# A routed mixture of experts after an attention and retention layer: expert 0's rows turned by one-hot products, the first products' waits and the routing steps put in another order

## The chip, the cores and the metric

The kernel runs on one core of a Trainium2 chip. The metric is the time of one execution in microseconds (us), as the device reports it; lower is better. TensorE (PE) multiplies, VectorE (DVE) and ScalarE (ACT) work elementwise, GpSimd (POOL) does small elementwise work and starts indirect DMAs (gathers and scatters of rows), and SyncE (SP) starts the weight loads. The engines run on their own and wait for each other through semaphores.

## The reference

One layer works on 512 tokens of width 1024: RMS norm, one projection, attention and retention heads, an output projection added to x. Then each token picks one of 4 expert groups and 2 of the 4 experts in it; 16 gated MLPs of width 512 (each with 1024x512 gate and up weights and 512x1024 down weights, all float32) are weighted and added, and a last RMS norm follows.

```python
def hierarchical_moe(h, rg_w, rg_b, re_w, re_b, w_gate, w_up, w_down):
    hf = h.astype(jnp.float32)
    p_group = jax.nn.softmax(hf @ rg_w.astype(jnp.float32) + rg_b.astype(jnp.float32), axis=-1)
    g_prob, g_idx = lax.top_k(p_group, 1)
    e_logits = (hf @ re_w.astype(jnp.float32) + re_b.astype(jnp.float32)).reshape(
        -1, N_GROUPS, EXPERTS_PER_GROUP)
    sel = jnp.take_along_axis(e_logits, g_idx[:, :, None], axis=1)[:, 0]
    top_p, top_i = lax.top_k(jax.nn.softmax(sel, axis=-1), TOP_K_IN_GROUP)
    w = g_prob * top_p / jnp.sum(top_p, axis=-1, keepdims=True)
    ids = g_idx * EXPERTS_PER_GROUP + top_i
    combine = jnp.einsum('tk,tke->te', w, jax.nn.one_hot(ids, N_EXPERTS, dtype=jnp.float32))
    out = jnp.zeros(hf.shape, jnp.float32)
    for e in range(N_EXPERTS):
        y = (jax.nn.silu(h @ w_gate[e]) * (h @ w_up[e])) @ w_down[e]
        out = out + combine[:, e:e + 1] * y.astype(jnp.float32)
    return out

def hybrid_layer(...):
    ...
    x = x + (mix @ w_out).astype(x.dtype)
    h2 = rms_norm(x, norm2_g).reshape(B * S, -1)
    y = hierarchical_moe(h2, rg_w, rg_b, re_w, re_b, w_gate, w_up, w_down)
    return x + y.reshape(B, S, -1).astype(x.dtype)
```

## The kernel before, in words

**Stages.** The 512 tokens are four tiles of 128 (T = 4). The first stage, up to about 235 us, is the dense part: weight blocks g = 0 to 14 (N1 = 15), of which 11 to 14 are the output projection. The second is the experts, 16 of them, in blocks of 1024x512-element halves: six blocks (1 MB each) for every expert, two of gate, two of up, two of down. The text calls the block products of this stage 0, 1, 2 and so on; products 0 and 1 are expert 0's gate, 2 and 3 its up, 4 and 5 expert 1's gate, 6 and 7 expert 0's down, and so on (`step` on PE). One product is 12 matmuls: float32 is split in a high and a low part, and `triple` multiplies high by high, high by low and low by high.

**Splitting.** A block lands in one of 12 slots of the arena (RING2). ACT writes its high part (`split`, hi_ring, L894), DVE the low part (lo_ring, L1305). Both rings hold three blocks, so ACT may split block n only when product n-3 is done. Blocks 0 and 1 are split in four pieces of 512 columns each (`split_piece`, L704 on ACT, L1000 on DVE).

**Loads.** SP issues block loads in order; a load waits until its slot's last user has been split (lo_done), and some of the first 12 wait for other users of the arena: load 8 for expert 0's gather (`rows_in[0]`).

**Routing.** `norm2(t)` on DVE writes tile t of the normed rows h2, POOL stores it to DRAM (h2_dram). `logits` on PE gives 20 logits for each token; `gate` on DVE finds each token's two experts (pair_hot, pair_any); bf16 products of pair_any with a triangle give each token's rank within its expert (rank_ready); `find_ranks` and `mark` on DVE make one-hot rows of the ranks (at_rank), POOL makes the records of token numbers (index_records, L558), and `list_fields` on PE multiplies the two into the lists: which token sits in row r of expert e. DVE copies them to `meta` (L1322, lists_ready), and POOL then gathers the rows of experts 0 and 1 (L575). A second set of `list_fields` products carries the tokens' weights (weights_set, weights_made, info_made). The four tiles' routing is in two parts, tiles 0 and 1 (EARLY) and tiles 2 and 3.

**First products.** PE waits for expert 0's gather, transposes its 128 rows in 8 blocks (`turn`, L1502), ACT and DVE split them (L899, L1015; x_hi, x_lo), and product 0 starts. Between, PE runs 21 `keep_clock` products (L1510) whose result nobody reads. The rows of expert 1 are transposed between products 2 and 3 (`turn_rows(1)`), those of expert e+2 in step e.

**Flags.** DVE counts for every expert how many tokens it got, how many quarters of 128 rows that is (quarters, by which POOL shortens its later gathers and scatters), places of the records (slot_idx), and flags for lists longer than 128, with running sums (over_set). All of that (L1354 to L1379) stands before DVE's split of block 3, and ACT waits for over_set before its first silu (L937), which makes room in PSUM for the rest.

**Order.** Nothing schedules this code; each engine runs its instructions as written, in order.

## Time and profile before

| | us |
|---|---|
| median of 3 runs | 552.17 (551.52 to 552.62) |
| the profiled execution, its own time | 552.4 |
| its span in the trace | 550.6 |
| PE busy in the span | 536.9 |
| DVE busy | 421.3 |
| ACT busy | 353.3 |
| mean granted TensorE clock | 0.996 |

The span is measured from the first to the last record; the profiled execution's own time is 1.8 us longer than its span. The trace gives for each instruction its start, its duration, and what ended the idle time before it. The chain of waits is followed back from the last instruction, so its rows are those that set the end. PE's rows overlap by a fraction of a microsecond, because matmuls are pipelined: from start to start a 128x512 product of this kernel takes 0.23 us.

### The profile page before, as it was taken

How to read it: one execution, taken by the hardware profiler on the slowest of the kernel's cores; microseconds unless marked ns; L12 is line 12 of the kernel's file. 1: busy time of each engine (PE TensorE's matmuls, PEld its weight loads, DVE VectorE, ACT ScalarE, POOL GpSimd, SP SyncE). 2: the span in 40 equal slices, each digit the busy share in tenths (PEclk: the TensorE clock that was granted, in tenths of full speed). 3: DMA queues.
4: the chain of work that ended last, by engine and by line, in shares of the span. 5: the costliest groups of instructions: out<-in, count | busy, mean ns of one | idle time of the engine just before them, and what ended most of it. 6: DMA issues, size and time to landing. Idle time of an engine off the chain costs nothing.

```text
span 550.6 us, 7873 instructions
## 1 busy us (share of the span) xinstructions
PE 536.9 (98%) x2662; PEld 438.5 (80%) x2663; DVE 421.3 (77%) x580; ACT 353.3 (64%) x470; POOL 91.3 (17%) x113
## 2 busy tenths in 40 slices
PE   7999999999999999999999999999999999999995
PEld 5988777777877888877788888888888888888883
DVE  5654599554864753588989898988989898988986
ACT  5563654780326253355778978788778978788745
POOL 3260000000000000031412222022212222110420
PEclk9999999999999999999999999999999999999998
DMA  8999122323020237639999999999999999999796
GB/s 322 371 283 401 42 71 77 76 79 77 0 77 0 78 114 251 234 138 313 349 380 373 379 394 382 367 371 376 392 352 374 375 390 373 376 390 393 251 208 212
DMA packets 63821, 144.03 MB, mean 262 GB/s; under 512 B 3833, under 2 KB 13361, under 8 KB 63665
## 3 DMA queue, kind: packets, MB, share of 16 engines
q1 hardware_dynamic: 56528, 120.24, 61.4%
q0 software_dynamic: 7120, 22.90, 13.7%
q10 hardware_dynamic: 144, 0.52, 0.3%
q8 instruction: 15, 0.25, 0.2%
q14 instruction: 14, 0.11, 0.1%
HBM read 132.77 MB, written 14.30 MB: 267 GB/s over the span
## 4 chain that ended last, share of the span: by engine, by line
PE 88%; DVE 5%; ACT 2%; DMA 2%; issue 1%; POOL 0%; DVEq 0%; POOLq 0%
PE ps L1495 25%; PE ps L1497 24%; PE ps L1496 24%; PE ps L1502 7%; PE ps L1646 2%; PE ps L1632 2%; PE ps L1608 1%; PE ps L1578 1%; PE ps L1673 1%; DMA arena<-h_dram,meta 1%; DMA arena<-norm_g 1%; DVE lo_ring L1305 1%; DVE act_lo L1015 1%; PE ps L1896 1%; DVE res L1474 0%
## 5 line engine op out<-in xcount | busy, mean ns | idle before, releaser
L1305 DVE TENSOR_TENSOR lo_ring<-arena,hi_ring 128x2048 fp32r<-128x2048 f32 x94 | 213.8, 2288 | 26.9 <-ACT hi_ring L894 26.8
L1495 PE MATMUL ps<-hi_ring,act_hi 128*128 128x512 f32 x576 | 229.8, 399 | 1.5 <-DVE lo_ring L1305 1.1
L1497 PE MATMUL ps<-hi_ring,act_lo 128*128 128x512 f32 x576 | 224.9, 390 | 0.0
L1496 PE MATMUL ps<-lo_ring,act_hi 128*128 128x512 f32 x576 | 224.4, 390 | 0.0
L894 ACT ACTIVATE hi_ring<-arena 128x2048 fp32r<-128x2048 f32 x94 | 180.2, 1917 | 28.1 <-PE ps L1497 28.1
L1495 PEld LDWEIGHTS ps<-hi_ring,act_hi 128*128 128x128 f32 x576 | 108.3, 188 | 23.5 <-issue 2.4
L1497 PEld LDWEIGHTS ps<-hi_ring,act_lo 128*128 128x128 f32 x576 | 108.1, 188 | 23.3
L1496 PEld LDWEIGHTS ps<-lo_ring,act_hi 128*128 128x128 f32 x576 | 108.4, 188 | 20.9
L1005 DVE SCALAR_TENSOR_TENSOR lo_ring<-arena,over,hi_ring 128x512 fp32r<-128x512 f32 x40 | 29.2, 747 | 29.4 <-ACT hi_ring L708 29.2
L1015 DVE TENSOR_TENSOR act_lo<-ps,act_hi 128x512 fp32r<-128x512 f32 x56 | 36.7, 683 | 7.6 <-ACT act_hi L742 5.6
L600 POOL DMA_INDIRECT arena<-h_dram,gather_idx x14 | 34.7, 2478 | 24.0 <-issue 24.0
L1502 PE MATMUL ps<-keep,arena 128*128 128x128 f32 x268 | 36.9, 279 | 1.6 <-DMA arena<-h_dram,meta 1.2
L1502 PEld LDWEIGHTS ps<-keep,arena 128*128 128x128 f32 x268 | 30.7, 143 | 6.6 <-issue 1.9
L606 POOL DMA_INDIRECT y_dram<-y,row_info x14 | 13.2, 943 | 98.5 <-issue 98.5
L708 ACT ACTIVATE hi_ring<-arena,over 128x512 fp32r<-128x512 f32 x40 | 27.5, 718 | 0.4 <-DVE over L1035 0.4
L554 POOL DMA_DIRECT2D arena<-norm_g x1 | 0.6, 556 | 153.4 <-PE ps L1502 153.4
L1495 PE MATMUL ps<-act_hi,hi_ring 128*128 128x256 f32 (+1 forms) x64 | 22.0, 343 | 0.5 <-DVE act_lo L1015 0.5
L914 ACT ACTIVATE act_hi<-ps 128x512 fp32r<-128x512 f32 x15 | 9.0, 599 | 19.8 <-PE ps L1502 19.8
L1496 PE MATMUL ps<-act_lo,hi_ring 128*128 128x256 f32 (+1 forms) x64 | 21.5, 336 | 0.0
L1497 PE MATMUL ps<-act_hi,lo_ring 128*128 128x256 f32 (+1 forms) x64 | 21.5, 336 | 0.0
L929 ACT ACTIVATE y<-ps,row_info 128x512 f32<-128x512 f32 x28 | 19.0, 680 | 3.1 <-PE ps L1497 3.1
L1294 DVE TENSOR_TENSOR res<-res,ps 128x512 f32<-128x512 f32 x8 | 5.5, 687 | 18.6 <-PE ps L1497 18.6
(237 smaller groups left out, 523.0 us busy)
## 6 DMA issues: line engine op xcount, KB each, us to landing
arena<-w_gate SPq DMA_DIRECT2D x32, 1024.0 KB, 16.6
arena<-w_up SPq DMA_DIRECT2D x32, 1024.0 KB, 17.6
arena<-w_down SPq DMA_DIRECT2D x32, 1024.0 KB, 15.2
arena<-w_in SPq DMA_DIRECT2D x16, 512.0 KB, 7.2
y_dram<-arena POOLq DMA_DIRECT2D x8, 512.0 KB, 11.2
res<-y_dram POOLq DMA_DIRECT2D x8, 512.0 KB, 9.8
arena<-w_in SPq DMA_DIRECT2D x2, 1024.0 KB, 10.9
arena<-w_out SPq DMA_DIRECT2D x4, 512.0 KB, 6.5
```

What stands on the lines that cost most here:

```text
L600: by_length(e, lambda n: pool.indirect_dma_start(x_rows[b][0:n, :], None, h2_dram, bass.IndirectOffsetOnAxis(ap=gather_idx[0:n, b:b + 1], ...
L606: by_length(e, lambda n: pool.indirect_dma_start(y_dram, bass.IndirectOffsetOnAxis(ap=row_info[0:n, 4 * b + 1:4 * b + 2], axis=0), y[0:n, ...
L708: ins = nc.scalar.activation(dst, src, ACT.Copy, scale=gain)
L894: nc.scalar.activation(hi(N1 + n12), raw(n12), ACT.Copy).then_inc(hi_done, 1)
L929: nc.scalar.activation(y_buf[b][:, a * 512:(a + 1) * 512], ps[:, 2 + a, :], ACT.Copy, scale=row_info[:, 4 * b + 2:4 * b + 3].bitcast(F32)) ...
L1005: ins = nc.vector.scalar_tensor_tensor(dst, src, gain, src_hi.bitcast(F32), ALU.mult, ALU.subtract)
L1015: nc.vector.tensor_tensor(dst, ps[:, bank, :].rearrange("p (k s) -> p k s", k=4), src_hi.bitcast(F32), ALU.subtract).then_inc(done, 1)
L1305: nc.vector.tensor_tensor(lo(N1 + n12), raw(n12), hi(N1 + n12).bitcast(F32), ALU.subtract).then_inc(lo_done, 1)
L1495: nc.tensor.matmul(dst, a_hi, b_hi, start=start, stop=False)
L1496: nc.tensor.matmul(dst, a_hi, b_lo, start=False, stop=False)
L1497: return nc.tensor.matmul(dst, a_lo, b_hi, start=False, stop=stop)
L1502: ins = nc.tensor.transpose(ps[:, bank, i * P:(i + 1) * P], blk, ident)
```

## The change

Expert 0's rows are no longer gathered. DVE makes for each tile t a 128x128 one-hot matrix (`first_hot`) of the tokens' ranks in expert 0's list (`find_first`), and PE multiplies the h2 tile, block by block, with it (`first_rows`, L1827): the sum over the four tiles is expert 0's rows, already turned, in the PSUM banks where the transposes stood before. For that the four h2 tiles get four places (`h2_home`), two of them in the arena's slots 9 and 10, so loads 9 and 10 wait for these products (x_turned); load 8 waits for the last store of h2.

Gathers of experts 1, 2 and 3 are issued whole (`gather_whole`), from `meta` itself. The keep_clock products in this place are gone. Product 0 no longer waits for lo_done. The list products stand behind product 0, the weights' list products behind product 1. On DVE lists_ready comes after the weights; the sums of the gate go to POOL; quarters, slots and flags go into the steps of experts 0 and 1 (`set_lengths`, `set_slots`, `set_flags`, `sum_flags`). POOL copies the row numbers of experts 0 and 1 (`copy_info`) before gather 3. The buffers y0 and y1 change places.

```diff
+        h2_home = [region(O_BIAS, D), region(O_BIAS + D, D), x_rows[1], x_rows[0]]
+        first_hot = region(O_BIAS + 2 * D, T * P).rearrange("p (t s) -> p t s", t=T)
...
@@ SP, loads of the first ring @@
-                if n == RING2 - 4:
-                    sp.wait_ge(rows_in[0], 16)
+                if n == O_BIAS // GRAN - 1:
+                    sp.wait_ge(h2_out[T - 1], 16)
+                elif n == O_BIAS // GRAN:
+                    sp.wait_ge(x_turned, 1)
+                elif n == O_BIAS // GRAN + 1:
+                    sp.wait_ge(x_turned, 2)
...
@@ POOL @@
+            pool_done(nc.gpsimd.tensor_tensor(diff.rearrange("p t g j -> p (t g j)"), route[:, 704:768], route[:, 640:704], ALU.subtract))
+            pool_done(nc.gpsimd.tensor_tensor(diff, diff, lg[:, :, 1:, :], ALU.mult))
...
+            for n in (8, 4, 2):
+                pool_done(nc.gpsimd.tensor_tensor(folded[:, :, 0:n], folded[:, :, 0:n], folded[:, :, n:2 * n], ALU.add))
+            nc.gpsimd.tensor_tensor(route[:, 864:868].unsqueeze(2), folded[:, :, 0:1], folded[:, :, 1:2], ALU.add).then_inc(gate_d, 1)
...
+            pool.wait_ge(x_turned, 2)
...
+            gather_whole(1)
+            gather_whole(2)
             pool.dma_start(gain2, bass.AP(final_g.tensor, 0, [[0, P], [1, D]])).then_inc(gain_in, 16)
...
+            pool.wait_ge(info_made, 1)
+            for e in range(2):
+                copy_info(e, e)
+            pool.wait_ge(x_turned, 4)
+            gather_whole(3)
...
@@ ACT @@
             split(2, 2, 16)
-            rows_hi(0, 1)
+            nc.scalar.activation(stat[:, 46:47], eps[:, 0:1], ACT.Exp)
+            rows_hi(0, 1, (0,))
+            act.wait_ge(gate_d, 1)
+            nc.scalar.activation(route[:, 848:868], route[:, 848:868], ACT.Exp).then_inc(gate_e, 1)
+            rows_hi(0, 1, (1,))
+            nc.scalar.activation(stat[:, 47:48], eps[:, 0:1], ACT.Silu)
             split(3, 3, 16)
-            act.wait_ge(over_set, 1)
...
@@ DVE @@
+            def find_first(t0, t1, ahead):
+
+                last = t1 == T
+                step_done(nc.vector.tensor_scalar(miss[:, t0:t1], standing[:, t0:t1, 0, 0], 2.0, 2.0 * S, ALU.is_ge, ALU.mult))
+                dve.wait_ge(rank_ready, 2 if last else 1)
+                step_done(nc.vector.tensor_tensor(first_rank[:, t0:t1], ahead, miss[:, t0:t1], ALU.add))
+                for t in range(t0, t1):
+                    nc.vector.tensor_scalar(first_hot[:, t, :], order, first_rank[:, t:t + 1], None,
+                                            ALU.is_equal).then_inc(first_hot_set, 1)
...
@@ DVE, step @@
                 for c in range(PER_E):
                     split(e * PER_E + 4 + c, (4 + PER_E * b + c) % RING2)
+                    if first and c == 0 and b == 0:
+                        rows_lo(1, 3)
+                    if first and c == 4 and b == 0:
+                        set_slots()
+                    if first and c == 5 and b == 0:
+                        set_flags()
+                    if first and c == 0 and b:
+                        sum_flags((1, 2, 4))
+                    if first and c == 2 and b:
+                        sum_flags((8, 16, 32))
...
@@ PE @@
+            def first_rows(t, a):
+
+                pe.wait_ge(h2_ready, t + 1)
+                pe.wait_ge(first_hot_set, t + 1)
+                for i in range(4):
+                    ins = nc.tensor.matmul(ps[:, 4 + a, i * P:(i + 1) * P], h2_home[t][:, row_cols(a, i)],
+                                           first_hot[:, t, :], start=(t == 0 and i == 0), stop=(t == T - 1 and i == 3),
+                                           skip_group_check=True)
+                return ins
...
-            keep_clock(21, 0)
...
+                if k0 or not first:
+                    pe.wait_ge(lo_done, n + (split_value(N1 + n12 + RING2) - n12 - RING2))
```

PE before, from the last list products to product 0 (L1510 is keep_clock, L1760 list_fields, L1502 the transposes, L1495 the first matmul of a product):

```order
L1760 MATMUL ps<-act_lo 128x32 [waits onehot_ready,index_ready]
L1760 MATMUL ps<-act_lo 128x32
L1760 MATMUL ps<-act_lo 128x32 [waits onehot_ready]
L1760 MATMUL ps<-act_lo 128x32
L1510 MATMUL ps<-hi_ring 128x512 x21
L1502 MATMUL ps<-keep,arena 128x128 [waits rows_in0]
L1502 MATMUL ps<-keep,arena 128x128 x7
L1760 MATMUL ps<-act_lo 128x32 [waits weights_set]
L1760 MATMUL ps<-act_lo 128x32 x7
L1495 MATMUL ps<-hi_ring,act_hi 128x512 [waits lo_done,x_lo]
```

The same place after (L1847 the last rank product, L1827 first_rows, L1839 list_fields, L1559 to L1561 a product, L1566 the transposes of expert 1):

```order
L1847 MATMUL ps<-y_69,count_w 128x16
L1827 MATMUL ps<-arena 128x128 [waits first_hot_set,h2_ready]
L1827 MATMUL ps<-arena 128x128 x3
...
L1559 MATMUL ps<-hi_ring,act_hi 128x512 [waits x_lo]
...
L1839 MATMUL ps<-act_lo 128x32 [waits onehot_ready,index_ready]
...
L1559 MATMUL ps<-hi_ring,act_hi 128x512 [waits lo_done,x_lo]
...
L1839 MATMUL ps<-act_lo 128x32 [waits weights_set]
...
L1559 MATMUL ps<-hi_ring,act_hi 128x512 [waits lo_done]
...
L1566 MATMUL ps<-keep,arena 128x128 [waits x_lo,rows_in1]
```

Five groups of four L1827 matmuls stand between the rank products and product 0; the lists moved behind product 0, and PE's next wait for a gather is that for expert 1's rows.

DVE before, from the second find_ranks to the weights (L1233 and L1235 find_ranks, L1238 mark, L1322 the lists' copy with lists_ready, L1000 pieces of block 1, L1340 to L1347 the weights):

```order
L1233 TENSOR_TENSOR y_68<-y_68,ps 128x2x32 [waits hot_ready,rank_ready]
L1235 TENSOR_REDUCE y_68<-y_68 128x2x2 [waits dve_step]
L1238 TENSOR_TENSOR act_lo<-keep,y_68 128x2x128 [waits dve_step]
L1238 TENSOR_TENSOR act_lo<-keep,y_68 128x2x128
L1322 TENSOR_SCALAR meta<-ps 128x16x2 [waits lists_made]
...
L1000 TENSOR_TENSOR lo_ring<-arena,hi_ring 128x512 [waits hi_done] x4
...
L1340 TENSOR_REDUCE y_68<-y_68 128x4 [waits gate_e]
```

And after (L1282 first_hot, L1269 and L1271 find_ranks, L1286 mark, L1051 the low parts of expert 0's rows, L1036 pieces of block 1, L1386 the weights, L1391 the lists' copy):

```order
L1282 TENSOR_SCALAR arena<-keep,y_69 128x128 [waits dve_step]
L1282 TENSOR_SCALAR arena<-keep,y_69 128x128
L1269 TENSOR_TENSOR y_69<-y_69,ps 128x2x32 [waits hot_ready,rank_ready]
...
L1286 TENSOR_TENSOR act_lo<-keep,y_69 128x2x128 x3
...
L1051 TENSOR_TENSOR act_lo<-ps,act_hi 128x512 [waits x_hi]
L1036 TENSOR_TENSOR lo_ring<-arena,hi_ring 128x512 [waits hi_done] x2
...
L1379 TENSOR_REDUCE y_69<-y_69 128x4 [waits gate_e]
...
L1391 TENSOR_SCALAR meta<-ps 128x16x2 [waits lists_made]
```

The copy of the lists, which POOL's gathers wait for, stood right behind the marks and now stands behind the pieces of block 1, both halves of expert 0's rows and the weights.

## Rows read from the trace of the kernel before

**Rows 1.** Busy time by engine in 270 to 290 us: us, PE, PEld, DVE, ACT, POOL, clock, DMA share, GB/s.

```profile
270.00:290.00 20.00, 20.00 (x96) 16.70 (x95) 18.10 (x12) 16.61 (x16) 5.86 (x5) 1.00 1.04 376
```

**Rows 2.** The chain that ended last, in order of time: start us, us, what.

```profile
242.95 0.20 DVE meta L1322
...
243.22 0.81 issue
244.03 4.90 DMA arena<-h_dram,meta
248.97 0.67 PE ps L1502 x4
...
258.10 1.91 ACT hi_ring L894
...
261.81 2.29 DVE lo_ring L1305
```

**Rows 3.** PE's instructions: start us, us, line, out<-in, count, idle before and who ended it.

```profile
249.82 1.04 PE L1760 MATMUL ps<-act_lo 128*128 128x32 f32 x8
251.04 0.49 PE L1495 MATMUL ps<-hi_ring,act_hi 128*128 128x512 f32 x1 [0.18 <-DVE act_lo L1015]
...
259.34 1.04 PE L1502 MATMUL ps<-keep,arena 128*128 128x128 f32 x8
...
264.24 0.47 PE L1495 MATMUL ps<-hi_ring,act_hi 128*128 128x512 f32 x1 [1.13 <-DVE lo_ring L1305]
...
284.71 0.60 PE L1502 MATMUL ps<-keep,hid 128*128 128x128 f32 x4
...
542.11 1.99 PE L1920 MATMUL ps<-res,keep 128*128 128x512 f32 x4
```

**Rows 4.** DVE's instructions, in the same columns.

```profile
241.20 0.21 DVE L1233 TENSOR_TENSOR y<-y,ps 128x64 f32<-128x64 f32 x1
...
241.70 0.76 DVE L1238 TENSOR_TENSOR act_lo<-keep,y 128x256 fp32r<-128x256 f32 x2
...
244.00 2.48 DVE L1000 TENSOR_TENSOR lo_ring<-arena,hi_ring 128x512 fp32r<-128x512 f32 x4
...
246.60 0.17 DVE L1334 TENSOR_SCALAR y<-y 128x16 f32<-128x16 f32 x1
...
247.32 0.16 DVE L1340 TENSOR_REDUCE y<-y 128x4 f32<-128x16 f32 x1
...
248.52 0.62 DVE L1347 TENSOR_TENSOR act_lo<-y,act_hi 128x128 fp32r<-128x128 f32 x2
...
253.80 0.28 DVE L1357 TENSOR_TENSOR y<-y,keep 128x128 f32<-128x128 f32 x1
...
257.38 0.19 DVE L1379 CAST over<-y 128x48 int32<-128x48 f32 x1
...
283.69 0.68 DVE L1388 TENSOR_TENSOR hid<-silu_g,ps 128x512 f32<-128x512 f32 x1
```

**Rows 5.** Gathers L575 (direct from meta, x2): DMA from issue to landing.

```profile
DMA to landing us min/median/max: 4.9/5.6/6.4
```

**Rows 6.** Gathers L600 (later experts, x14), the same view.

```profile
DMA to landing us min/median/max: 8.1/8.7/9.8
```

**Rows 7.** POOL's instructions, in the columns of the third group.

```profile
256.33 1.04 POOL L600 DMA_INDIRECT arena<-h_dram,gather_idx  x1 [2.19 <-issue]
...
262.33 2.60 POOL L600 DMA_INDIRECT arena<-h_dram,gather_idx  x1 [1.64 <-issue]
```

**Rows 8.** SP's queue: weight loads issued, in the same columns.

```profile
248.95 0.92 SPq L451 DMA_DIRECT2D arena<-w_up  x2
```

**Rows 9.** The chain in the retention stage: two records for each float32 matmul of 128x128.

```profile
132.31 2.23 PE ps L1646 x20
```

**Rows 10.** Busy time in two stretches behind PE's end, in the columns of the first group.

```profile
546.00:547.00 1.00, 0.00 (x0) 0.00 (x0) 0.96 (x3) 0.00 (x0) 0.00 (x0) 0.88 0.70 283
547.00:548.00 1.00, 0.00 (x0) 0.00 (x0) 0.58 (x1) 0.00 (x0) 0.00 (x0) 0.50 0.96 389
```

More of the change, by code:

```diff
@@ L1379, in _, with set_lengths @@
-            nc.vector.tensor_copy(over[:, UNITS + 1:2 * UNITS + 1], flags[cur]).then_inc(over_set, 1)
-            def step(b, e, last=False):
+            def set_lengths():
+                step_done(nc.vector.tensor_scalar(quarters, count, float(QUARTER), None, ALU.is_gt))
+                for i in (2, 3):
+                    step_done(nc.vector.scalar_tensor_tensor(quarters, count, float(QUARTER * i), quarters,
+                                                             ALU.is_gt, ALU.add))
+                nc.vector.tensor_copy(meta_v[:, :, 3:4], quarters.unsqueeze(2)).then_inc(lengths_made, 1)
@@ new lines, in _, with set_flags, sum_flags @@
+            flags = [r(64 * i, UNITS) for i in range(2)]
+            def set_flags():
+                for i in range(1, S // P):
+                    ins = nc.vector.tensor_scalar(flags[0][:, (i - 1) * E:i * E], count, float(P * i), None, ALU.is_gt)
+                step_done(ins)
+                nc.vector.tensor_copy(over[:, 0:UNITS], flags[0])
+                step_done(nc.vector.memset(over[:, UNITS:UNITS + 1], 0))
+            def sum_flags(shifts):
+                for shift in shifts:
+                    cur = (shift.bit_length() - 1) % 2
+                    a, b = flags[cur], flags[1 - cur]
+                    nc.vector.tensor_copy(b[:, 0:shift], a[:, 0:shift])
+                    step_done(nc.vector.tensor_tensor(b[:, shift:], a[:, shift:], a[:, 0:UNITS - shift], ALU.add))
@@ L1383, in step @@
+            def step(b, e, last=False, first=False):
                 for c in range(PER_E):
                     split(e * PER_E + 4 + c, (4 + PER_E * b + c) % RING2)
+                    if first and c == 0 and b == 0:
[8 more added lines that the diff above has]
+                        sum_flags((8, 16, 32))
+                        nc.vector.tensor_copy(over[:, UNITS + 1:2 * UNITS + 1], flags[0]).then_inc(over_set, 1)
@@ L1390, in step @@
                         row_lo(hid_t[1], 6, hid_t[0], hid_hi, e + 1, hid_lo)
+                        if first and b == 0:
+                            set_lengths()
                     if c == 3 and not last:
                         rows_lo(b, e * 2 + 5)
-            split(3, 3)
-            rows_lo(1, 3)
-            with dve.Fori(0, E // 2 - 1) as q:
+            for e in range(2):
+                step(e, e, first=True)
+            with dve.Fori(1, E // 2 - 1) as q:
                 for b in range(2):
@@ L1763, in list_fields @@
                 return ins
-            pe.wait_ge(index_ready, 2)
-            pe.wait_ge(onehot_ready, 1)
-            list_fields(7, 0, 0, True, False)
-            keep_clock(6, 0)
             pe.wait_ge(pair_ready, 2)
@@ L1791, in turn_rows, with product @@
                          ).then_inc(x_turned, 1)
-            def product(bank, acts, k0, n, n12, start, stop):
-                pe.wait_ge(lo_done, n + (split_value(N1 + n12 + RING2) - n12 - RING2))
+            def product(bank, acts, k0, n, n12, start, stop, first=False):
+                if k0 or not first:
+                    pe.wait_ge(lo_done, n + (split_value(N1 + n12 + RING2) - n12 - RING2))
                 for k in range(4):
```

189 lines of the change are left out of this document (90 added, 99 removed).

## The prediction

> **What bounds the kernel now.** I read the busy times by stretch first, then the chain of waits, then each engine's rows around the start of the experts. In the expert stage PE is busy all of 270 to 290 us at the full clock, while DVE is busy 18.10 of the 20 us [rows 1]. So from about 268 us to the end every microsecond by which PE's stream of products starts sooner is a microsecond of the kernel, unless DVE, with 1.9 us of 20 to spare, falls behind. Before that PE is not the bound. The chain there goes through the copy of the lists at 242.95, POOL's issue, the gather of expert 0's rows, landing 4.90 us after 244.03, and the transposes at 248.97 [rows 2]. Product 0 starts at 251.04, product 3's transposes at 259.34, and product 4 at 264.24 after a wait of 1.13 us for DVE's split of block 4 [rows 3]. That split is late since ACT began its part at 258.10, behind the flags [rows 2]. From product 4 on nothing holds PE. The start of product 4 is therefore what I follow: 264.24 before.
>
> **Product 0.** The rank products end near 241.20, where DVE takes them [rows 4]. What precedes them keeps its length to some 0.1 us: DVE gains find_first and two one-hot matrices and loses the first mark, PE's first one-hot products lie where keep_clock stood. Behind them PE has five groups of four 128x128 float32 products. The nearest row is the retention stage's: 20 records, two for each matmul, in 2.23 us, 0.223 us a matmul [rows 9], so 0.89 us a group and 4.5 us for five. DVE's one-hots for tiles 2 and 3 are ready at about 241.9 and are not waited for, since the first of the five groups is of tile 1. ACT and DVE split the first half at 243.9 (three groups), and need 1.4 us for it (transposes' end at 249.64 to product 0 at 251.04 [rows 2, 3]), 245.3. PE is done at 241.2 + 4.5 = 245.7: **product 0 starts at 245.7, 5.3 us sooner**. That it doesn't wait for lo_done is worth nothing by itself: block 0 was split long ago, and block 1's pieces are only needed by product 1.
>
> **The lists come later.** What does not get sooner is the gather of expert 1, between products 2 and 3. The lists' products now follow product 0, and DVE's copy follows much more. DVE in order: one-hots to 241.9, ranks 0.5 (241.20 to 241.70), four marks at 0.38 each 1.5 [rows 4], so 243.9; the first half's low part at 245.3; two of the pieces (2.48 us for four [rows 4]) to 246.5; the second half, turned at 245.7, ready at 247.1; two pieces to 248.3; the weights' chain, 1.8 us (247.32 to 248.52 + 0.62) [rows 4], to 250.1; the copy 0.2, so 250.3. PE's list products (PE free at 248.5, about 1.0 us [rows 3]) are done at 249.5 and don't hold it. Before, the copy was done at 243.15. From there to POOL's issue it is 0.87 us [rows 2]: **gather 1 is issued at 251.2**. POOL's new chain of seven small operations feeds only the exponentials, which aren't needed before 248.3; were it 2 us late, the copy would be some 1 us late. The copies of row numbers ahead of gather 3 and the exchange of y0 and y1 cost nothing I can find.
>
> **How long gather 1 takes** decides the result. The two that met an idle DMA system, or the first of the loads, landed after 4.9 and 6.4 us [rows 5], the fourteen later ones, among the weight loads, after 8.1 to 9.8 us, median 8.7 [rows 6]. Loads 8 and on were held until 248.95 by expert 0's gather [rows 8]; now load 8 waits for the last store of h2 and loads 9 and 10 for PE's one-hot products, so weights flow from about 244 us, six loads of them before gather 1. I take 8.3 us, which the first of the fourteen took (issued at 256.33, some 7 us after the loads began): **it lands at 259.5**.
>
> DVE's state matters for the issue as well: POOL's part took 1.04 us when DVE ran its small flag operations, and 2.60 us at 262.33, while DVE subtracted whole blocks [rows 7]. Gather 1 will be issued just as DVE subtracts block 2. The Trainium skill (SBUF — State Buffer, section SBUF: two separate sides) says that descriptors for POOL's DMAs are held up while DVE occupies the port pair it shares with GpSimd. The two rows fit it, though their row counts differ too; by it gather 1 would land about 1 us later, at 260.5, and the kernel would end about 1 us later than my sum.
>
> **Product 4.** Three products took 8.3 us (251.04 to 259.34 [rows 3]), 2.77 each. Product 0 ends at 248.5, lists 249.5, product 1 at 252.2, weights' lists 253.2, product 2 at 256.0. There PE stands until 259.5, 3.5 us, with no keep_clock left. Transposes and product 3 took 3.8 us (259.34 to 264.24 less 1.13); the split of block 4 isn't late any more, as it needs only product 1 and the flags are gone from its front. Product 4 starts at 259.5 + 3.7 = 263.2: **1.0 us sooner** is left of 5.3.
>
> **The flags.** The small operations from 253.80 to 257.57 (3.8 us) and the quarters from 246.60 to 247.32 and a last one (0.8 us) [rows 4], 4.6 us of DVE, were in front of product 4, where they delayed block 4 only. Now they stand in steps 0 and 1, between block splits, where DVE is nearly full. Before the second silu product of DVE (283.69, done at 284.37; PE takes it at 284.71 [rows 3, 4], a margin of 0.3 us) go the quarters 0.8, slots 1.1, flags 0.6 and half the sums 0.9, 3.4 us. DVE's idle time from 269 to 284 is 1.9 / 20 of it, 1.4 us [rows 1]. So PE waits 3.4 - 1.4 - 0.3 = 1.7 us there; as ACT's share of that idle time shifts a little with PE I take 1.5. Bounds: 0.9, if PE's earlier short waits give DVE room, and 2.2, if the second sums (1.3 us in step 1) find no room either. PE never gives this back.
>
> **Sum.** -1.0 + 1.5 = +0.5 us. The profiled execution took 552.4 us for a span of 550.6; its sum is 552.9, and against the median of the runs (552.17) it is **552.7 us**. The end of the kernel, weights included, moves with PE: the last loads are far ahead of their use, so I charge nothing there.
>
> **Rivals.**
> (1) Gather 1 is quick, faster. If few loads are in front of it, it lands after 4.9 to 6.4 us, 1.9 to 3.4 us sooner than I take; at 4.9 us PE doesn't stand at all longer than 0.1 us. Sum -1.4 to -2.9, 549.3 to 550.8. For it: PE's one-hot products hold loads 9 and 10 back a little. Against: all fourteen gathers among loads took over 8 us [rows 6]. With DVE's stalls smaller than I make them (0.9, and none in a kind case) the same side is reached with 8.3 us: down to -1.0.
> (2) The clock falls, slower. PE ends at 544.10, and in 546 to 547 us its granted clock is 0.88, then 0.50, the lower level of 1.2 GHz [rows 3, 10]: it fell under 2.8 us after the last product. The wait for gather 1 is 3.5 us, with nothing in it; before, filler stood in front of such a wait. It decides from a wait of about 2.8 us. At 1.2 GHz each product takes 2.7 us more; I charge one half to one product, 1.4 to 2.7 us, as no row shows the way back up: sum +1.9 to +3.2, 554.1 to 555.4. The Trainium skill (TensorE: Matmul & The Clock Gate, section HAM oscillation — how this bites in real kernels) reports kernels whose waits for DMAs throttle PE again and again; here it would be once. This is a rule by which the change loses.
> (3) The change doesn't bring product 0 forward, as float32 products or POOL's chain are dearer than their rows: if first_rows took twice as long, product 0 came at 250 and gather 1, behind the same DVE order, about 4 us later: the sum is +4.5 us, 556.7. Against: the retention row is the same shape and type.
>
> **How the numbers follow.** Chances: my sum, gather after 7.7 to 9 us, 0.40; quick gather or hardly a stall of DVE 0.25; clock fall or descriptors held up 0.30; dearer products 0.05. Range: from 550.2 (landing 6.4 us, DVE stall 0.9, -2.0 with rounding) to 554.9, which takes in the landing after 9.8 us (+2.0, 554.2) and most of the clock case. A run can tell about 0.2%, 1.1 us, from no change. Faster by more than that 0.25, within it 0.40, slower 0.35.
>
> **What would show it.** Product 0 near 245.7, the lists' copy near 250.3, gather 1 landing near 259.5 and PE idle for about 3.5 us before the transposes of expert 1 with granted clock 1.00; product 4 near 263.2 and then short waits of PE for DVE, 1 to 2 us in all, until about 292. Wrong, if the gather lands before 257, if clock 0.5 shows up around 259 to 263, or if PE has no wait for DVE in steps 0 and 1.

## The result: slower by 0.4%

The changed kernel took 555.11 us (median of 10 runs, 554.09 to 558.91) against 552.35 us before, with the same number of runs beside it. The ratio is 1.0043, 95% interval 1.0026 to 1.0061: slower by more than the 0.2% that a run can tell, where I held "no change" the likeliest. Against the 552.17 us of the prediction the ratio makes 554.5, inside the range of 550.2 to 554.9; the plain median lies 0.2 us above it. The profiled execution took 554.35 us for a span of 552.6 (before: 552.4 and 550.6), so the span grew by 2.0 us. It is one of the shorter of the ten; the rest of the difference between the medians isn't in this trace. Both kernels also have longer executions at a lower mean clock (of 74 of the kernel before, run beside the experiments, 50 took 551.39 to 552.78 us at 0.994 or more, and 24 took 553.40 to 556.95 us at 0.993 or less), and of the ten runs of each kernel that are compared here, the shorter ones, five of the changed and seven of the other, have medians of 554.35 and 552.17 us, 2.2 us apart and close to the 2.0 us of the traces.

PE's instructions of the changed kernel (start, duration, line, out<-in, count, idle before and who ended it), which answer to [rows 3]:

```profile
245.62 0.48 PE L1559 MATMUL ps<-hi_ring,act_hi 128*128 128x512 f32 x1
...
259.98 1.09 PE L1566 MATMUL ps<-keep,arena 128*128 128x128 f32 x8 [4.06 <-DMA arena<-h_dram,meta]
260.83 0.48 PE L1559 MATMUL ps<-hi_ring,act_hi 128*128 128x512 f32 x1
...
262.33 0.63 PE L1560 MATMUL ps<-lo_ring,act_hi 128*128 128x512 f32 x1
...
265.25 0.39 PE L1559 MATMUL ps<-hi_ring,act_hi 128*128 128x512 f32 x1
...
286.52 0.66 PE L1566 MATMUL ps<-keep,hid 128*128 128x128 f32 x4 [0.64 <-DVE hid L1450]
...
304.31 0.60 PE L1566 MATMUL ps<-keep,hid 128*128 128x128 f32 x4
```

Product 0 starts 5.4 us sooner. All of it is gone at the transposes of expert 1's rows (259.98, 0.6 us later than before), product 4 is 1.0 us late (265.25, before 264.24), the second turned hidden block (PE's four transposes of expert 1's hidden rows, 286.52) 1.8 us (before 284.71), the third 1.9 us. The chain that ended last shows why the transposes are late, as in [rows 2]:

```profile
250.18 0.04 DVE meta L1391
...
250.38 0.81 issue
251.19 8.76 DMA arena<-h_dram,meta
```

Busy time by engine, with PE first and the granted clock third from the end, answers to [rows 1]:

```profile
259.00:260.00 1.00, 0.02 (x1) 0.02 (x1) 0.00 (x0) 0.00 (x0) 0.00 (x0) 1.00 1.02 393
...
261.00:262.00 1.00, 1.00 (x5) 0.77 (x4) 0.69 (x2) 1.00 (x3) 0.65 (x1) 0.62 1.03 408
262.00:263.00 1.00, 1.00 (x4) 0.81 (x3) 0.60 (x1) 1.00 (x1) 0.41 (x1) 0.50 1.03 408
263.00:264.00 1.00, 1.00 (x3) 0.76 (x3) 0.41 (x1) 0.56 (x1) 0.00 (x0) 0.50 1.01 395
264.00:265.00 1.00, 1.00 (x4) 0.81 (x3) 1.00 (x1) 0.00 (x0) 0.00 (x0) 0.67 1.03 391
...
270.00:290.00 20.00, 19.36 (x92) 15.77 (x91) 19.52 (x38) 15.99 (x15) 5.96 (x4) 1.00 1.02 374
```

The clock is still 1.00 while PE stands in the wait of 4.06 us, and falls to 0.50 (1.2 GHz) at about 261.2 us (0.62 as the mean of 261 to 262), 1.3 us after PE has begun again; the matmuls of product 3 then start 0.43 us apart instead of 0.23. Later DVE is busy 19.52 of 20 us, where it was 18.10.

This trace has a second stretch at 0.50 that the one of the kernel before hasn't:

```profile
9.00:10.00 1.00, 1.00 (x6) 0.71 (x5) 0.90 (x2) 0.58 (x1) 0.00 (x0) 0.50 1.02 406
```

It lies in the first stage, from about 8.7 to 12 us, and costs nothing: the product at 14.17 us before starts at 14.19. So a mean clock (0.990 here, 0.996 before) doesn't tell what a fall costs, and one has to know where it lies.

### The profile page after: what moved, and what is told of

It is laid out like the page before. It is cut to its first block, busy times and chain, and to the rows that moved or that the text cites. A ratio compares the mean times of both kernels' runs of the same rounds, so it can differ in the third digit from the quotient of the medians.

```text
span 552.6 us, 7898 instructions
## 1 busy us (share of the span) xinstructions
PE 535.9 (97%) x2685; PEld 439.6 (80%) x2686; DVE 421.8 (76%) x584; ACT 353.5 (64%) x471; POOL 95.9 (17%) x117
## 4 chain that ended last, share of the span: by engine, by line
PE 85%; DVE 7%; DMA 2%; ACT 2%; issue 2%; POOL 0%; POOLq 0%; DVEq 0%; ACTq 0%
PE ps L1559 24%; PE ps L1561 23%; PE ps L1560 23%; PE ps L1566 7%; DVE lo_ring L1353 2%; PE ps L1710 2%; PE ps L1696 2%; DMA arena<-h_dram,meta 2%; PE ps L1672 1%; PE ps L1642 1%; PE ps L1737 1%; DMA arena<-norm_g 1%; DVE act_lo L1051 1%; PE ps L1967 1%; PE ps L1827 1%
## 5 line engine op out<-in xcount | busy, mean ns | idle before, releaser
L1559 PE MATMUL ps<-hi_ring,act_hi 128*128 128x512 f32 x576 | 230.4, 400 | 0.2 <-DVE act_lo L1204 0.2
L1561 PE MATMUL ps<-hi_ring,act_lo 128*128 128x512 f32 x576 | 225.6, 392 | 0.0
L1561 PEld LDWEIGHTS ps<-hi_ring,act_lo 128*128 128x128 f32 x576 | 108.4, 188 | 23.4
L1559 PEld LDWEIGHTS ps<-hi_ring,act_hi 128*128 128x128 f32 x576 | 108.7, 189 | 22.0 <-issue 1.0
L1051 DVE TENSOR_TENSOR act_lo<-ps,act_hi 128x512 fp32r<-128x512 f32 x56 | 36.8, 684 | 10.6 <-ACT act_hi L776 5.6
L1566 PE MATMUL ps<-keep,arena 128*128 128x128 f32 x260 | 35.8, 278 | 5.0 <-DMA arena<-h_dram,meta 4.1
L1566 PEld LDWEIGHTS ps<-keep,arena 128*128 128x128 f32 x260 | 29.6, 142 | 9.8 <-DMA arena<-h_dram,meta 4.5
L630 POOL DMA_INDIRECT arena<-h_dram,gather_idx x12 | 31.4, 2615 | 20.3 <-issue 20.3
L636 POOL DMA_INDIRECT y_dram<-y,row_info x14 | 15.0, 1074 | 95.3 <-issue 95.3
L929 ACT ACTIVATE act_hi<-ps 128x512 fp32r<-128x512 f32 x32 | 17.3, 593 | 10.1 <-PE ps L1566 6.0
L1559 PE MATMUL ps<-act_hi,hi_ring 128*128 128x256 f32 (+1 forms) x64 | 22.1, 345 | 0.1
L1561 PE MATMUL ps<-act_hi,lo_ring 128*128 128x256 f32 (+1 forms) x64 | 21.5, 336 | 0.0
L944 ACT ACTIVATE act_hi<-ps 128x512 fp32r<-128x512 f32 x15 | 9.0, 601 | 19.4 <-PE ps L1566 19.4
```

What stands on the lines that cost most here:

```text
L630: by_length(e, lambda n: pool.indirect_dma_start(x_rows[b][0:n, :], None, h2_dram, bass.IndirectOffsetOnAxis(ap=gather_idx[0:n, b:b + 1], ...
L929: nc.scalar.activation(xt[b][0][:, 4 * a:4 * a + 4, :], ps[:, 4 + a, :].rearrange("p (k s) -> p k s", k=4), ACT.Copy).then_inc(x_hi, 1)
L1051: nc.vector.tensor_tensor(dst, ps[:, bank, :].rearrange("p (k s) -> p k s", k=4), src_hi.bitcast(F32), ALU.subtract).then_inc(done, 1)
L1559: nc.tensor.matmul(dst, a_hi, b_hi, start=start, stop=False)
L1561: return nc.tensor.matmul(dst, a_lo, b_hi, start=False, stop=stop)
L1566: ins = nc.tensor.transpose(ps[:, bank, i * P:(i + 1) * P], blk, ident)
```

## The experiments

Two points of PE's stream tell most: the start of product 4 and the start of the third turned hidden block, both read as in the first block of rows above. All times are us; the kernel before, run beside them, took 552.36 to 552.54.

| kernel | median | ratio to before, 95% | product 4 | third turned block | from one to the other |
|---|---|---|---|---|---|
| before | 552.35 | | 264.24 | 302.40 | 38.16 |
| changed | 555.11 | 1.0026 to 1.0061 | 265.25 | 304.31 | 39.06 |
| 1 filler in the wait | 553.88 | 1.0007 to 1.0041 | 264.09 | 303.54 | 39.45 |
| 2 lists early | 549.62 | 0.9924 to 0.9968 | 259.95 | 299.40 | 39.45 |
| 3 loads held | 555.20 | 1.0023 to 1.0064 | 260.45 | 299.89 | 39.44 |
| 4 before, no filler | 555.76 | 1.0036 to 1.0075 | 267.63 | 305.85 | 38.22 |
| 5 changed, no extras | 554.15 | 1.0015 to 1.0043 | 265.85 | 303.93 | 38.08 |
| 6 lists early, sums late | 549.41 | 0.9921 to 0.9956 | 260.00 | 299.43 | 39.43 |
| 7 lists early, no extras | 548.42 | 0.9913 to 0.9958 | 259.92 | 298.19 | 38.27 |
| 8 DVE held, first try | 555.39 | 1.0028 to 1.0066 | 266.71 | 305.72 | 39.01 |
| 9 sums behind low part | 549.65 | 0.9910 to 0.9953 | 260.15 | 299.58 | 39.43 |
| 10 flags there too | 549.81 | 0.9928 to 0.9968 | 259.57 | 299.27 | 39.70 |
| 11 DVE held | 552.55 | 0.9973 to 1.0005 | 263.11 | 302.54 | 39.43 |

The third turned hidden block of the kernel before:

```profile
302.40 0.60 PE L1502 MATMUL ps<-keep,hid 128*128 128x128 f32 x4
```

### 1. Is it the clock? Filler in the wait

```diff
                 if first:
+                    for _ in range(14):
+                        nc.tensor.matmul(ps[:, 2, :], act_hi[:, 0:P], act_hi[:, 0:SEG], start=True, stop=True)
                     turn_rows(1, 16, 2)
```

> The changed kernel with 14 filler matmuls (128x512, bfloat16, their results never read) on PE between the second set of lists' products and the wait for expert 1's rows; nothing else differs. They fill about 3.2 us of the 4.06 us that PE stands there. Clock theory: the fall of the granted clock to 0.50 at 261.4 to 264.7 us costs some 9 matmul groups 1.6 us. With the wait filled the clock stays at 1.00, product 4 starts at 263.6 instead of 265.25, and the kernel takes 1.6 us less than the changed one: 553.5 against its 555.1. Rival, landing theory: the time is lost by the late landing of the gather alone and the clock is a passenger (as DVE's split or the products' own inputs would hold product 4 anyway): product 4 stays near 265 and the kernel within 0.4 us of 555.1.

PE's instructions with the filler:

```profile
255.82 3.33 PE L1897 MATMUL ps<-act_hi 128*128 128x512 f32 x14
260.41 1.09 PE L1566 MATMUL ps<-keep,arena 128*128 128x128 f32 x8 [1.25 <-DMA arena<-h_dram,meta]
...
264.09 0.39 PE L1559 MATMUL ps<-hi_ring,act_hi 128*128 128x512 f32 x1
```

The clock stays at 1.00 in every stretch from 256 to 290 us. The transposes begin 0.43 us later than in the changed kernel (the gather took 9.16 us here), and product 4 still begins 1.16 us sooner: at product 4 the fall costs 0.43 + 1.16 = 1.6 us, as expected. Of this some 0.4 us are given back behind it, since the distance to the third turned block is 39.45 us here and 39.06 in the changed kernel. That block comes 0.77 us sooner, the profiled execution takes 0.4 us less, and the median is 1.2 us lower, but the changed kernel's ten runs hold more of the long ones. The landing theory falls: with an even later landing product 4 is sooner. The clock isn't the whole of the loss, though: at 1.00 all through, this kernel is still slower than the one before (1.0007 to 1.0041), with the third turned block 1.14 us later.

### 2. Is it the order of the lists?

```diff
                 first_rows(3, a).then_inc(x_turned, 1)
+                if a == 0:
+                    pe.wait_ge(index_ready, 4)
+                    for t in range(T):
+                        pe.wait_ge(onehot_ready, t + 1)
+                        ins = list_fields(7, 0, t, t == 0, t == T - 1)
+                    ins.then_inc(lists_made, 1)
...
             rows_lo(0, 1, (0,))
+            dve.wait_ge(lists_made, 1)
+            nc.vector.tensor_scalar(meta_v[:, :, 0:2], ps[:, 7, 0:2 * E].rearrange("p (e f) -> p e f", f=2), float(NO_ROW),
+                                    None, ALU.add).then_inc(lists_ready, 1)
             for piece in range(2):
```

The same lines are taken out behind product 0 and ahead of `split(2, 2)`.

> The changed kernel with the lists' products moved ahead: PE makes them between the one-hot products of the last tile's first half and those of the second half, and DVE copies the lists right after the first half of expert 0's low part, ahead of its first two pieces. Nothing is left out. Lists theory (my prediction's: what eats the gain is that expert 1's gather is issued at 250.4 to 251.2): the copy moves from 250.02 to about 246.3, the issue to about 247, product 0 comes about 1 us later (246.6). The gather lands at 254.5 to 255.7 if it takes 7.5 to 8.8 us, PE stands for less than 0.5 us, the clock stays at 1.00, product 4 starts at 259.5 to 260.5, and the kernel takes 549 to 550 us, 5 us less than the changed one and 2.5 to 3.5 us less than the one before. Rival, DMA theory: the landing is set by the loads in front of it and not by its issue; it lands at 259 to 260 again, product 4 at 264 to 265, and the kernel stays within 1 us of 555.1.

POOL's first gather, and PE's transposes and product 4:

```profile
247.89 1.12 POOL L603 DMA_INDIRECT arena<-h_dram,meta  x1 [3.45 <-PE ps L1827]
```

```profile
256.33 1.03 PE L1566 MATMUL ps<-keep,arena 128*128 128x128 f32 x8
...
259.95 0.39 PE L1559 MATMUL ps<-hi_ring,act_hi 128*128 128x512 f32 x1
```

With nothing left out, this beats both kernels: 549.62 us, 2.7 less than before and 5.5 less than the changed one. DVE's copy is at 245.60, and the gather, 3.3 us sooner, isn't waited for. It could go sooner still: now it waits for the last one-hot product, since its target holds the rows of tile 2 (another target wasn't tried). Of the 5.30 us by which product 4 is sooner than in the changed kernel, 3.65 are the transposes' start (256.33 for 259.98), and 1.65 are what run 1 measured for the clock, which stays at 1.00 here. Both moves belong together: in the changed kernel PE's list products, behind product 0, start at 248.43 and take 0.96 us, so DVE's copy alone could have gone only some 0.6 us sooner. The DMA theory falls as far as the issue goes; the next run shows that the loads do lengthen the gather.

### 3. Are the weight loads in the gather's way?

```diff
                     sp.wait_ge(h2_out[T - 1], 16)
+                    sp.wait_ge(rows_in[1], 16)
```

> The changed kernel with SP's weight loads from the eighth of the expert stage on held until expert 1's rows have landed; nothing else differs. Contention theory: the gather takes 8.76 us since weight loads are in front of it in the DMA engines. Alone it takes 4.9 to 6.4 us as expert 0's two gathers did in the kernel before, lands at 256.1 to 257.6, PE stands for at most 1.5 us, the clock stays at 1.00, product 4 starts at 260.7 to 262.2, and the kernel takes 551 to 552.5 us. Descriptor theory: POOL's part took 2.19 us with DVE subtracting whole blocks, against 1.05 us for the third gather of the same form, and that is what is long; then it takes 7.5 us or more with no load beside it, and the time stays at 554 to 555. Third outcome: the loads themselves come too late for products 5 and on, PE waits for weights after 262 us, and what is gained is given back.

The chain, and the waits of the engines in 256 to 535 us (engine and tile, who was waited for: us in total, times, longest):

```profile
251.39 5.34 DMA arena<-h_dram,meta
```

```profile
ACT hi_ring L925 <- DMA arena<-w_gate: 9.0, 9, 1.3
...
ACT hi_ring L925 <- DMA arena<-w_down: 5.8, 9, 0.7
PE ps L1567 <- DVE hid L1451: 3.0, 8, 0.6
```

Busy time by engine: the stretch of the gather and a late one.

```profile
250.00:260.00 10.00, 9.37 (x50) 7.66 (x49) 8.47 (x9) 5.76 (x6) 6.77 (x6) 1.00 0.35 109
...
350.00:370.00 20.00, 19.46 (x93) 16.00 (x92) 17.11 (x12) 16.00 (x14) 3.93 (x4) 1.00 1.04 377
```

Without loads beside it the same gather, with the same 2.19 us of POOL's part, lands after 5.34 us: 3.4 us of the 8.76 are contention, and product 4 comes 4.8 us sooner than in the changed kernel. Nothing of that reaches the end. DMA was busy 0.35 of 250 to 260 us instead of all of it, the stage's DMA share is 1.04 from then on, and from 330 us ACT waits for weights, and PE through DVE. PE's last products, at 545.18, also wait 1.35 us for y_dram; that is a part of the 5.3 us that this kernel loses on the changed one behind the third turned block. The third outcome came, 80 us later than I had thought. It is what makes the loads' early start in the changed kernel right, and holding them wrong.

### 4. Does such a wait lower the clock in the kernel before too?

```diff
             ins.then_inc(lists_made, 1)
-            keep_clock(21, 0)
```

> The kernel before without the 21 filler matmuls that it runs on PE between the lists' products and the transposes of expert 0's rows; nothing else differs. PE then stands for about 5 us there. Clock theory: such a wait with nothing in it lets the granted clock fall to 0.50 shortly after PE has begun again, for some 3 us, as at 261.4 us in the changed kernel; product 4 starts 1.3 to 2 us later than 264.24, unless the wait of 1.13 us for block 4's split takes up a part of it, and the kernel takes 1 to 2 us more, 553.3 to 554.3. Rival: what lowered the clock in the changed kernel was something else there, the clock stays at 1.00 and the time within 0.3 us of 552.3.

PE's transposes, then busy time by engine:

```profile
249.30 1.97 PE L1502 MATMUL ps<-keep,arena 128*128 128x128 f32 x8 [6.03 <-DMA arena<-h_dram,meta]
```

```profile
249.00:250.00 1.00, 0.70 (x4) 0.70 (x5) 0.51 (x2) 0.00 (x0) 0.00 (x0) 0.50 0.68 172
...
256.00:257.00 1.00, 1.00 (x4) 0.80 (x4) 0.89 (x8) 0.00 (x0) 0.00 (x0) 0.75 1.06 410
```

The clock theory holds, and the price is twice what I expected: here the clock is at 0.50 before PE starts, and stays there until 256.5. Transposes, weights' lists and nine matmuls run at half speed, and product 4 is 3.4 us late. The wait for block 4's split (1.11 us) takes up nothing: DVE starts that split at 265.20, where it was 261.81, as late as PE. The rival falls.

### 5 and 7. What do slots, flags and sums cost?

The table calls them the extras.
Both leave out slots, flags and running sums in DVE's steps 0 and 1; run 5 is the changed kernel, run 7 has the lists early.

```diff
-                    if first and c == 4 and b == 0:
-                        set_slots()
-                    if first and c == 5 and b == 0:
-                        set_flags()
-                    if first and c == 0 and b:
-                        sum_flags((1, 2, 4))
                     if first and c == 2 and b:
-                        sum_flags((8, 16, 32))
...
+                        nc.vector.memset(slot_idx[:, :], 0).then_inc(slots_ready, 1)
+                        nc.vector.memset(over[:, 0:2 * UNITS + 1], 0).then_inc(over_set, 1)
```

> The changed kernel without the slots, the flags and their running sums in DVE's steps 0 and 1 (3.6 us of DVE; a copy and two fills, 0.3 us, stand in their place, and the four small operations for the lengths stay). It leaves out the records and flags of lists longer than 128 rows, which these inputs don't have. DVE theory: of the 2.0 us that the changed kernel's span is longer, 0.8 us come from these operations (product 4 is 1.0 us late, the second turned hidden block 1.8 us). Without them PE has no wait of 0.64 us for DVE's silu product, the second turned hidden block comes 20.5 us after product 4 as before (21.3 us with them), and the kernel takes 0.8 us less, 554.3. My prediction's own price for all of them was 1.5 us, by which 553.6. Rival: the extras are free, DVE being held by ACT or PE anyway, and the time stays within 0.3 us of 555.1.

> The kernel with the lists early, and without slots, flags and sums, as in the run with those left out of the changed kernel (it leaves out the records and flags of lists longer than 128 rows). It bounds what a better place for them could give: between product 4 and the second turned hidden block the kernel with the lists early took 21.70 us, the one before 20.47 us. DVE theory: 1.2 us less than 549.6, 548.4. Rival: 0.8 us less as in the changed kernel, since the rest is the clearing of a backlog that has nothing to do with them.

In run 5 the second turned hidden block comes 20.4 us after product 4, and the third 38.08 us after it, 1.0 less than in the changed kernel. PE is busy all of 270 to 290 us again:

```profile
270.00:290.00 20.00, 20.00 (x96) 16.67 (x95) 18.25 (x20) 16.94 (x15) 5.94 (x5) 1.00 1.02 362
```

The median is 1.0 us below the changed kernel's. In run 7 it is 1.2 us below that with the lists early (549.62), and the distance 1.18 us shorter. So they cost PE 1.2 to 1.3 us at the full clock and 0.9 to 1.0 in the changed kernel. The slow clock seems to have given DVE some room: with the same work on DVE the distance is 39.06 and 39.01 us in the two kernels whose clock fell ahead of product 4 (changed, run 8), and 39.43 to 39.45 in the four whose clock didn't (runs 1, 2, 3, 11).

### 6, 9 and 10. A better place for them?

Run 6 moves the first three sums to the last three, behind the silu product; run 9 moves all six behind the low part of the hidden block; run 10 moves the flags there too. All have the lists early. The diff of run 9:

```diff
                         row_lo(hid_t[1], 6, hid_t[0], hid_hi, e + 1, hid_lo)
+                        if first and b:
+                            sum_flags((1, 2, 4, 8, 16, 32))
...
```

> The kernel with the lists early (the second experiment), and the first three of the six running sums moved from ahead of DVE's second silu product to behind it, with the other three; nothing is left out. If the DVE term is set by what stands ahead of that silu product, 0.9 us less there takes away the 0.67 us that PE waits, and the kernel takes 548.9 against 549.6. Rival: the sums then delay the split behind them, PE waits 0.9 us there instead, and the time is the same.

> The kernel with the lists early, and all six running sums behind DVE's second hidden block (its low part) in step 1; nothing is left out. With all six between the silu product and that low part, PE waited 0.40 us for the low part, and the third turned hidden block came at 299.43, as with the lists early alone (299.40); without slots, flags and sums it came at 298.19. If it is only the place ahead of something that PE takes soon which costs, this place gives 0.8 to 1.2 us: third turned hidden block at 298.2 to 298.6, kernel 548.4 to 548.8. Rival, DVE is full: the work of 1.9 us delays the splits behind it instead, PE waits for them, and the time stays at 549.4 to 549.6.

> As the run before this one, with the flags (0.6 us) moved to the same place too, out of step 0. DVE then has 1.9 us of extras in step 0 (lengths and slots) and 2.5 us in step 1 in place of 3.4 and 1.0. Place theory: the second turned hidden block comes 20.5 us after product 4 or less, the same 548.4 or 0.1 less. Full-DVE theory: PE waits for splits in step 1, 549.4 to 549.9.

PE's waits, first of run 6 (sums between silu product and low part), then of run 9 (behind the low part):

```profile
285.49 0.50 PE L1557 MATMUL ps<-hi_ring,act_hi 128*128 128x512 f32 x1 [0.40 <-DVE act_lo L1051]
...
540.31 1.98 PE L1990 MATMUL ps<-res,keep 128*128 128x512 f32 x4 [1.30 <-DMA res<-y_dram]
```

```profile
291.24 0.50 PE L1557 MATMUL ps<-hi_ring,act_hi 128*128 128x512 f32 x1 [0.38 <-DVE lo_ring L1353]
```

The wait of 0.67 us at the silu product goes and comes back elsewhere: from product 4 to the third turned block it is 39.45, 39.43, 39.43 and 39.70 us for four placings. The rival holds each time: DVE is full there (19.57 to 19.62 of 270 to 290 us in all four), and of the four places tried, all in steps 0 and 1, none is cheaper. Steps behind these, and POOL, weren't tried. Run 6's last row shows a second limit: PE is ready for its last products at about 539.0 and waits for the sums that POOL has the DMAs make in memory. In run 9 the same wait is 1.03 us; in the kernel before PE's weight load waits 0.31 us there, in run 10 0.17 us, and in run 2 nothing does. So the chain lies close behind PE and holds it in some executions; a kernel much faster than 549 us may have to shorten it too.

### 8 and 11. Does DVE hold up POOL's gather?

Run 8 released DVE by a semaphore that POOL's queue gave at the issue, and so 0.2 us too soon, so that it made the overlap longer and not shorter; run 11 released it by a small fill behind the gather. The diff is that of run 11.

```diff
             gather_whole(1)
+            nc.gpsimd.memset(gather_idx[:, 0:1], 0).then_inc(pool_step, 1)
             gather_whole(2)
...
+            dve.wait_ge(pool_step, 7)
             split(2, 2)
             split(3, 3)
```

> The changed kernel with DVE's split of block 2 held until POOL has issued expert 1's gather; nothing else differs. Port theory (the Trainium skill, SBUF — State Buffer, section SBUF: two separate sides, says that DVE can hold up the descriptors of POOL's DMAs): POOL's part of the gather, 2.19 us in the changed kernel where DVE subtracts block 2 meanwhile, falls to about 1.05 us as that of the third gather there and of the first with the lists early, the rows land some 1.1 us sooner, at 258.8, the products of expert 1 start 1.1 us sooner, and the kernel takes 1.1 us less, 554.0, or 2.5 us less, 552.6, if the clock stays up with a shorter wait. Queue theory: loads in front of the gather in the DMA engines set the landing; POOL's part is shorter but the rows land at 259.5 to 260 again and the time stays at 555.1. By both, block 2 is split up to 1.2 us later, and product 2 may start up to 1 us later, within the time that PE stands anyway.

> The changed kernel with DVE's splits of blocks 2 and 3 held until POOL's engine has done its part of expert 1's gather, by a small fill that POOL makes right behind it. The earlier try of this released DVE 0.2 us before POOL's part began (250.32 and 250.51), and that part took 3.10 us beside the subtraction; here it should run alone. Port theory: POOL's part takes 1.0 to 1.2 us in place of 2.19, and the rows land 8.76 - 1.1 = 7.7 us after it begins. Queue theory: POOL's part is that short, but the rows land 8.3 us or more after it begins, as the loads in front of it decide. Block 2 is split 2.2 us later than in the changed kernel, so product 2 starts at some 254.5; the time from product 3 on follows the landing, and the kernel takes 555.1, or 554 by the port theory.

POOL's gathers of experts 1 and 2 and DVE's subtractions of whole blocks: of the changed kernel, of run 8 and of run 11.

```profile
250.11 4.47 DVE L1353 TENSOR_TENSOR lo_ring<-arena,hi_ring 128x2048 fp32r<-128x2048 f32 x2
251.19 2.19 POOL L603 DMA_INDIRECT arena<-h_dram,meta  x1 [6.99 <-DVE meta L1391]
253.68 1.79 POOL L603 DMA_INDIRECT arena<-h_dram,meta  x1 [0.30 <-issue]
```

```profile
250.32 4.49 DVE L1354 TENSOR_TENSOR lo_ring<-arena,hi_ring 128x2048 fp32r<-128x2048 f32 x2 [0.79 <-POOLq L607]
250.51 3.10 POOL L603 DMA_INDIRECT arena<-h_dram,meta  x1 [7.00 <-DVE meta L1392]
```

```profile
251.14 1.12 POOL L603 DMA_INDIRECT arena<-h_dram,meta  x1 [6.99 <-DVE meta L1392]
252.27 0.12 POOL L607 MEMSET gather_idx<- 128x1 int32 x1
252.42 4.49 DVE L1354 TENSOR_TENSOR lo_ring<-arena,hi_ring 128x2048 fp32r<-128x2048 f32 x2 [2.25 <-POOL gather_idx L607]
252.57 3.04 POOL L603 DMA_INDIRECT arena<-h_dram,meta  x1 [0.18 <-issue]
```

And PE's two waits in run 11:

```profile
254.77 0.50 PE L1561 MATMUL ps<-hi_ring,act_hi 128*128 128x512 f32 x1 [1.72 <-DVE lo_ring L1354]
...
259.41 1.09 PE L1568 MATMUL ps<-keep,arena 128*128 128x128 f32 x8 [1.60 <-DMA arena<-h_dram,meta]
```

POOL's part of one and the same gather takes 1.12 us with DVE quiet, 2.19 when it begins 1.1 us into DVE's subtraction of block 2, and 3.10 when it begins 0.2 us into it; expert 2's, now 0.15 us into the subtraction, 3.04. One subtraction takes 2.3 us, so the first of each pair ends at about 252.4, 252.6 and 254.7 us, and POOL's parts end 0.9 to 1.1 us behind that (253.38, 253.61, 255.61), although the second subtraction runs by then. So POOL's part looks held until the DVE instruction that runs when it begins is over, and then takes what it takes alone. This agrees with what the Trainium skill says (SBUF — State Buffer, section SBUF: two separate sides): of GpSimd and a DVE operation that needs the shared port pair, the one that starts first keeps the pair for the whole instruction.

Its worth for the landing is less sure. From the start of POOL's part the rows took 8.22 us in run 11, 8.76, 9.16 and 9.31 in the three executions with 2.19 (changed, 1, 5), and 9.77 in run 8. From the end of the part they took 6.57 to 7.12 us in all five, so that most of the hold-up, some 0.8 us of each microsecond, seems to reach the landing. But run 7 had 9.11 us with a part of 1.12, 4 us earlier in the kernel, and one execution each is little against what the loads vary. The 2.6 us that run 11 gains on the changed kernel (552.55, no different from before) come mostly from the clock: PE stands for 3.3 us in all, but in two parts, and the clock stays at 1.00. Product 4 is at 263.11, 2.1 us sooner: 0.6 by the transposes' start (259.41 for 259.98), 1.6 by the clock, the price of run 1 again.

## Why the prediction was right and wrong

**Product 0** at 245.7: measured 245.62. The price of a float32 one-hot group from the retention stage's rows was right.

**The lists late**: copy done at 250.3, measured 250.21 (it starts at 250.02); POOL's part from 251.2, measured 251.19. That this, and not product 0, decides is shown by run 2, where nothing else is moved and 5.5 us come back, 1.6 of them by the clock, which doesn't fall when the wait is gone.

**The gather's landing** after 8.3 us: 8.76. Right in kind, short by 0.46 us; nearer the median of the fourteen, 8.7, than their first, which I took. That loads make it long is shown by run 3 (5.34 us). The hold-up of POOL's part by DVE, which I had named beside this sum and left out of it, was there too, at 1.07 us (2.19 for the 1.12 of run 11); the gather whose 8.3 us I took had a part of 1.04.

**PE stands 3.5 us**: 4.06, 0.46 of it the landing and 0.1 since product 2's end came sooner.

**Product 4 at 263.2, with granted clock 1.00** is the step that failed: 265.25. Of the 2.05 us, 0.5 are the later landing (transposes at 259.98 for 259.5) and 1.6 the clock, which run 1 measured alone. The sum put the clock at nothing, with a wait of 3.5 us in it. Rival 2 was what came, at its own place and inside its price of 1.4 to 2.7 us. I had given it, with the held descriptors, 0.30 against 0.40 for my sum, although its own point of decision, a wait of 2.8 us, lay below the 3.5 us that my sum had PE stand. By my own numbers it should have been the likeliest. That the clock's record was still 1.00 all through the wait doesn't clear the wait: the fall came behind it. The Trainium skill (TensorE: Matmul & The Clock Gate, section HAM oscillation — how this bites in real kernels) tells of a matmul kernel whose waits for DMAs bring the clock down each time. The trace agrees that such a wait brings it down, with 0.50 in 262 to 264 us, though the transposes still began at 1.00. It is a part of the loss and not all of it: run 1 keeps the clock and is still slower than the kernel before.

**The flags** for 1.5 us: measured 0.9 in the changed kernel, 1.3 at the full clock (39.45 less 38.16), 1.2 by run 7. The mechanism was right: PE waits 0.64 us for DVE's silu product, the place that I had named (with 1.5 to 1.7 us). The term was 0.6 too large here, and 0.2 to 0.3 at the full clock.

**The sum**: -1.0 + 1.5 = +0.5 was predicted. Measured for product 4: +1.0, for the flags +0.9, so +1.9 at the third turned block and +2.0 in the span. The two misses that added (clock 1.6, landing 0.5) and the one that took away (0.6) make the 1.5 us between. That the time lies inside the range is so in part luck: the sum's own path would have given 0.1% and gave 0.4%, and the range held it because it had been drawn over most of rival 2's prices and because the flags were cheaper than I made them. Why so many of the changed kernel's executions are longer than the profiled one (five of ten take 555.5 us or more) no trace shows. The length of the clock's fall varies: after waits of 4.62 and 4.63 us it was about 3.4 us in run 5's profile (261.0 to 264.4) and 6.8 us in run 8's (259.3 to 266.1). That could be a part of it, but it is not shown, since the kernel before has such executions too.

**The two terms that weren't weighed**: that the gather's 3.4 us of contention can't be bought back by holding loads (run 3), and that behind PE a chain of POOL and DMA lies so close that PE waits for it in some executions (1.30 and 1.03 us in runs 6 and 9, nothing in run 2).

## What to carry to other kernels

When the head of a stage is moved forward, look at once for the next thing that the stage waits for, and whether the move put it further back: here one small copy, now behind 6 us of other work on DVE, and its products behind the one-hot products and product 0 on PE, ate the 5.4 us. Moving both ahead turned 0.4% of loss into 0.5% of gain. Filler that holds the clock belongs to the wait and not to its place in the code: where a change moves the wait, the filler has to move with it. Holding loads back makes a gather quick, but where DMA is busy all the time it is paid back in full, here only 80 us later.

## What the runs showed of the hardware that I had not expected

- The granted clock can fall after the wait, once the engine works again: in the changed kernel at about 261.2 us, 1.3 us behind the transposes' start, after a wait of 4.06 us. In run 8, after 4.63 us, it fell at about 259.3, with PE still standing, and was back at about 266.1. In run 4, after 6.03 us, it was down until 256.5. In run 11 the same engine stood for 3.3 us in two parts, and the clock stayed at 1.00.
- POOL's part of one gather of 128 rows took 1.12, 2.19 or 3.10 us. Where a DVE subtraction of a whole block (2.3 us) ran when it began, it ended 0.9 to 1.1 us behind the end of that one instruction, although DVE's next subtraction ran by then.
- The first gather of 128 rows landed after 4.86 to 5.34 us with no weight loads beside it (4.90 before, 4.86 in run 4, 5.34 in run 3), and expert 1's after 8.22 to 9.77 us among them. Without loads that is 3.15 to 3.27 us from the end of POOL's part (2.19 us in run 3, 1.63 in the other two).
